# Rows of the chosen tokens fetched by indirect DMAs instead of gathered by a product, in a two-layer mixture of experts

## The diff under test

The change touches the stage `Experts` alone, in both layers.

1. ScalarE's queue stores each quarter of `m.ht` to a buffer in HBM, `rows0` or `rows1` (tile token_rows), four stores of 512 KiB.
2. `m.pb` becomes part of `m.known`, 17 columns, the last of which is the token's own number. `places_tensor`, four products of 17 columns, gives each of the 128 slots its probabilities and its token's number. `places_vector` copies the number as an integer to `m.place`, the number and the slot's own probability to `m.gate`.
3. Pair 0 is gathered by the product as before (`first_gather_tensor`). For pairs 1 to 7, GpSimd issues one indirect DMA each (`rows_pool`): row `place[p]` of the stored tokens, 4 KiB, to partition p of `m.xr` (tile rows). `gather_tensor` then has eight transposes of 128x128 in place of the product. There is one `m.xr`; the fetch for pair i waits for the transposes of pair i - 1.
4. `m.pg`, its transposes and ScalarE's copy go; `give_vector` makes `m.pt` directly, by comparing `m.tok` (the token number along the row, by a running sum once per layer) with the slot's token and multiplying by its probability.
5. `NRING` is 17. Two buffers are added, which lie in `m.ht`; loads 15 and 16 wait for the end of the first gather and for the four stores, and load 17 is the first to wait for a weight's use. A last part of the diff, in `build`, only puts `rows_pool` into GpSimd's stream.

The diff, cut to its core:

```diff
...
 SLOPES = [2.0 ** (-8.0 * (h + 1) / 4) for h in range(4)]
-NRING = 15
+NRING = 17
 LEVELS = 6
...
         self.layer, self.name = layer, f"e{layer}"
-        ring = at.sb("experts" + L, [P, NRING - 2, 2, FF])
+        ring = at.sb("experts" + L, [P, NRING - 4, 2, FF])
         self.ht = at.sb("h_tm" + L, [P, NT, D])
-        self.pb = at.sb("probs" + L, [P, NT, NE])
+        self.known = at.sb("probs" + L, [P, NT, NE + 1])
+        self.pb = self.known[:, :, 0:NE]
         self.sl = at.sb("slots" + L, [P, NT, NE])
-        self.pet = at.sb("probs_e" + L, [NE, T])
         self.wk = k.W[0:NE, 0, :, :].rearrange("p (s k) c -> p s (k c)", s=2)
...
         self.pm = at.sb("pick" + L, [P, NT, 2, CAP])
-        self.pg = at.sb("give" + L, [P, NT, 2, CAP])
         self.pt = at.sb("give_t" + L, [P, T])
+        self.tok = at.sb("tokens" + L, [P, T])
+        self.xr = at.sb("rows" + L, [P, D])
+        self.place = k.nc.alloc_sbuf_tensor_at("place" + L, [P, 1], mybir.dt.uint32, offset=at.next)
+        at.next += 32
+        self.gate = at.sb("gate" + L, [P, 2, 2])
         self.hst = at.sb("hs_t" + L, [P, 2, 4, P])
...
         self.xs = k.W[:, 1, :, :]
-        self.ring = [ring[:, n, :, :] for n in range(NRING - 2)]
+        self.ring = [ring[:, n, :, :] for n in range(NRING - 4)]
         self.ring += [k.H[:, 4 * n:4 * n + 4, :].rearrange("p (k c) t -> p k (c t)", k=2) for n in range(2)]
+        self.ring += [self.ht[:, 2 * n:2 * n + 2, :] for n in range(2)]
         self.hs = k.SQ
...
             k.nc.sync.wait_ge(*k.at(m.used(n - NRING)))
+        elif n >= NRING - 2:
+            k.nc.sync.wait_ge(*k.at(f"{m.name}.gather0.1"))
+            for q in (2 * (n - NRING + 2), 2 * (n - NRING + 2) + 1):
+                k.nc.sync.wait_ge(*k.at(f"{m.name}.kept{q}"))
         unit_sync(k, m, n)
...
                                scale=m.rs[:, n:n + 1]), f"{name}.ht{n}.{h}")
+        s.dma_start(k.a[f"rows{m.layer}"][n * P:(n + 1) * P, :], m.ht[:, n, :]).then_inc(*k.up(f"{name}.rows{n}", f"{name}.kept{n}", 16))
...
     k.vec(v.tensor_tensor(pr, pr, SM[:, 0:NT].unsqueeze(2).broadcast_to([P, NT, NE]), ALU.subtract), f"{name}.centred")
-    k.vec(v.memset(m.pet[:, :], 1.0))
+    k.vec(v.memset(m.pt[:, :], 1.0))
     v.wait_ge(*k.at(f"{name}.exp"))
...
     k.vec(v.tensor_tensor(pr, pr, SM[:, 8:8 + NT].unsqueeze(2).broadcast_to([P, NT, NE]), ALU.mult), f"{name}.softmax")
+    k.vec(v.tensor_tensor_scan(m.tok[:, :], m.pt[:, :], m.pt[:, :], -1.0, ALU.mult, ALU.add))
+    for n in range(NT):
+        k.vec(v.tensor_copy(m.known[:, n, NE:NE + 1], k.con("dist", 384 - P * n, 1)))
     v.wait_ge(*k.at(f"{name}.probs"))
...
     k.vec(v.tensor_scalar(wk[:, 1, :], wk[:, 0, :], -1.0, None, ALU.is_equal))
-    k.vec(v.tensor_tensor_scan(wk[:, 0, :], m.pet[:, :], wk[:, 1, :], 0.0, ALU.mult, ALU.add))
+    k.vec(v.tensor_tensor_scan(wk[:, 0, :], m.pt[0:NE, :], wk[:, 1, :], 0.0, ALU.mult, ALU.add))
     k.vec(v.tensor_tensor(wk[:, 0, :], wk[:, 0, :], wk[:, 1, :], ALU.mult), f"{name}.ranks")
...
+def places_tensor(k, m, i):
+    t = k.nc.tensor
+    t.wait_ge(*k.at(f"{m.name}.pick{i}"))
+    for n in range(NT):
+        ins = k.mm(k.bank[7][:, 0:NE + 1], m.pm[:, n, :, :].rearrange("p e c -> p (e c)"), m.known[:, n, :], n == 0, n == NT - 1)
+    ins.then_inc(*k.up("tensor", f"{m.name}.found{i}"))
+def places_vector(k, m, i):
+    v, b, g = k.nc.vector, k.bank[7], m.gate[:, i % 2, :]
+    v.wait_ge(*k.at(f"{m.name}.found{i}"))
+    k.vec(v.tensor_copy(m.place[:, :], b[:, NE:NE + 1]), f"{m.name}.place{i}")
+    k.vec(v.tensor_copy(g[:, 0:1], b[:, NE:NE + 1]))
+    for e, r in enumerate(HALVES):
+        k.vec(v.tensor_copy(g[r, 1:2], b[r, 2 * i + e:2 * i + e + 1]), f"{m.name}.gate{i}" if e else None)
 def give_vector(k, m, i):
-    po = m.pb[:, :, 2 * i:2 * i + 2].unsqueeze(3).broadcast_to([P, NT, 2, CAP])
-    k.vec(k.nc.vector.tensor_tensor(m.pg[:, :, :, :], m.pm[:, :, :, :], po, ALU.mult), f"{m.name}.give{i}")
-def gather_tensor(k, m, i, h):
+    g = m.gate[:, i % 2, :]
+    k.vec(k.nc.vector.tensor_scalar(m.pt[:, :], m.tok[:, :], g[:, 0:1], g[:, 1:2], ALU.is_equal, ALU.mult), f"{m.name}.pt{i}")
+def rows_pool(k, m):
+    g = k.nc.gpsimd
+    for n in range(NT):
+        g.wait_ge(*k.at(f"{m.name}.kept{n}"))
+    for i in range(1, NPAIR):
+        g.wait_ge(*k.at(f"{m.name}.place{i}"))
+        if i > 1:
+            g.wait_ge(*k.at(f"{m.name}.gather{i - 1}.1"))
+        g.indirect_dma_start(m.xr[:, :], None, k.a[f"rows{m.layer}"], bass.IndirectOffsetOnAxis(m.place[:, 0:1], 0)).then_inc(
+            *k.up(f"{m.name}.found_rows", f"{m.name}.xr{i}", 16))
+def first_gather_tensor(k, m, h):
     t, bank = k.nc.tensor, k.bank
-    t.wait_ge(*k.at(f"{m.name}.pick{i}"))
+    t.wait_ge(*k.at(f"{m.name}.pick0"))
+    if h:
+        t.wait_ge(*k.at(f"{m.name}.gate0"))
     for c in range(4 * h, 4 * h + 4):
         for n in range(NT):
-            ins = k.mm(bank[6 + c // 4][:, (c % 4) * P:(c % 4 + 1) * P], m.ht[:, n, c * P:(c + 1) * P], m.pm[:, n, :, :],
+            ins = k.mm(bank[6 + h][:, (c % 4) * P:(c % 4 + 1) * P], m.ht[:, n, c * P:(c + 1) * P], m.pm[:, n, :, :],
                        n == 0, n == NT - 1)
-        if c % 4 == 3:
-            ins.then_inc(*k.up("tensor", f"{m.name}.gather{i}.{c // 4}"))
+    ins.then_inc(*k.up("tensor", f"{m.name}.gather0.{h}"))
+def gather_tensor(k, m, i, h):
+    t, bank = k.nc.tensor, k.bank
+    t.wait_ge(*k.at(f"{m.name}.xr{i}"))
+    t.wait_ge(*k.at(f"{m.name}.gate{i}"))
+    for c in range(4 * h, 4 * h + 4):
+        ins = k.turn(bank[6 + h][:, (c % 4) * P:(c % 4 + 1) * P], m.xr[:, c * P:(c + 1) * P])
+    ins.then_inc(*k.up("tensor", f"{m.name}.gather{i}.{h}"))
...
     route_tensor(k, m)
-    gather_tensor(k, m, 0, 0)
-    gather_tensor(k, m, 0, 1)
+    places_tensor(k, m, 0)
+    first_gather_tensor(k, m, 0)
+    first_gather_tensor(k, m, 1)
     for i in range(NPAIR):
         t.wait_ge(*k.at(f"{m.name}.xs{i}.1"))
+        if i + 1 < NPAIR:
+            places_tensor(k, m, i + 1)
         up_tensor(k, m, i, 0)
...
             scatter_tensor(k, m, i - 1)
-        t.wait_ge(*k.at(f"{m.name}.give{i}"))
-        for n in range(NT):
-            ins = k.turn(bank[7][:, n * P:(n + 1) * P], m.pg[:, n, :, :].rearrange("p e c -> p (e c)"))
-        ins.then_inc(*k.up("tensor", f"{m.name}.given{i}"))
         up_tensor(k, m, i, 1)
...
         if i + 1 < NPAIR:
-            t.wait_ge(*k.at(f"{m.name}.pt{i}"))
             gather_tensor(k, m, i + 1, 1)
...
     pick_vector(k, m, 0)
-    give_vector(k, m, 0)
+    places_vector(k, m, 0)
+    v.wait_ge(*k.at(f"{m.name}.gather0.1"))
+    pick_vector(k, m, 1)
     for i in range(NPAIR):
         if i + 1 < NPAIR:
-            v.wait_ge(*k.at(f"{m.name}.gather{i}.1"))
-            pick_vector(k, m, i + 1)
+            places_vector(k, m, i + 1)
+        if i + 2 < NPAIR:
+            pick_vector(k, m, i + 2)
         up_vector(k, m, i, 0)
...
             scatter_vector(k, m, i - 1)
-        if i + 1 < NPAIR:
-            v.wait_ge(*k.at(f"{m.name}.given{i}"))
-            give_vector(k, m, i + 1)
+        give_vector(k, m, i)
         up_vector(k, m, i, 1)
...
         up_scalar(k, m, i, 0)
-        s.wait_ge(*k.at(f"{m.name}.given{i}"))
-        k.act(s.copy(m.pt[:, :], k.bank[7][:, :]), f"{m.name}.pt{i}")
         up_scalar(k, m, i, 1)
...
+    for m in (experts0, experts1):
+        rows_pool(k, m)
     p, out = nc.sync, a["out"].rearrange("p (k t) -> p k t", k=KD)
...
         a["gates"] = nc.dram_tensor("merge_gates", (4 * KD, P, T), F32, kind="Internal").ap()
+        for layer in range(2):
+            a[f"rows{layer}"] = nc.dram_tensor(f"token_rows{layer}", (T, D), F32, kind="Internal").ap()
         a["out"] = nc.dram_tensor("out_0", (P, KD * T), F32, kind="ExternalOutput").ap()
```

4 lines of the change are left out of this document (2 added, 2 removed).

## The program it belongs to

```python
def _ec_moe(h, router, w1, w3, w2):
    bsz, n, _ = h.shape                          # 1, 512 tokens, 1024 features
    cap = EC_CAPACITY * n // N_EXPERTS           # 64 tokens for each of 16 experts
    probs = jax.nn.softmax(jnp.einsum('bnd,de->ben', h, router).astype(jnp.float32), axis=1)
    gates, idx = lax.top_k(probs, cap)
    bidx = jnp.arange(bsz)[:, None, None]
    xs = h[bidx, idx]
    a = jnp.einsum('becd,edf->becf', xs, w1)
    g = jnp.einsum('becd,edf->becf', xs, w3)
    y = jnp.einsum('becf,efd->becd', jax.nn.silu(a) * g, w2) * gates[..., None].astype(h.dtype)
    return jnp.zeros_like(h).at[bidx, idx].add(y)
```

## The kernel as it stood

| | us |
|---|---|
| median of 3 runs | 2473.7 |
| lowest and highest | 2468.04, 2473.74 |
| the profiled execution | not given beside its span; the median is 9.5 above the span |
| span of the profiled execution | 2464.2 |
| TensorE busy | 2299.2 (93%) |
| VectorE busy | 944.2 (38%) |
| ScalarE busy | 496.8 (20%) |
| moved by DMA | 557.00 MB, mean 226 GB/s |
| chain that ended last | TensorE 80%, VectorE 13%, ScalarE 3%, DMA 3% |

### One profiled run, no edit

One profiled execution on the slowest core, in us unless ns is written; L12 is line 12 of the kernel. 1 busy time (PEld: TensorE's weight loads), 2 busy tenths in 40 slices (PEclk: granted clock), 3 DMA queues, 4 the chain that ended last, 5 costly groups with the idle time before them and its releaser, 6 DMA issues.

```text
span 2464.2 us, 30598 instructions
## 1 busy us (share of the span) xinstructions
PE 2299.2 (93%) x12972; PEld 1162.4 (47%) x12972; DVE 944.2 (38%) x1668; ACT 496.8 (20%) x885; POOL 0.2 (0%) x4
## 2 busy tenths in 40 slices
PE   6999999799999998988799999999999999999697
PEld 1354345444444443436444444436885447644445
DVE  4648653301111113675211111126762446323474
ACT  1357100211111112021211111111112321113501
POOL 0000000000000000000000000000000000000000
PEclk9999999899999999999899999999999999999899
DMA  7613425499999993661799999972221221122151
GB/s 279 225 35 103 154 94 189 196 422 421 421 421 421 421 421 149 229 245 56 305 421 421 420 422 422 420 295 86 86 101 53 78 70 37 41 83 73 52 188 69
DMA packets 97012, 557.00 MB, mean 226 GB/s; under 512 B 13577, under 2 KB 14089, under 8 KB 40363
## 3 DMA queue, kind: packets, MB, share of 16 engines
q1 hardware_dynamic: 90432, 538.77, 55.7%
q10 hardware_dynamic: 6444, 16.28, 1.7%
HBM read 544.53 MB, written 10.49 MB: 225 GB/s over the span
## 4 chain that ended last, share of the span: by engine, by line
PE 80%; DVE 13%; ACT 3%; DMA 3%; issue 1%; ACTq 0%; SPq 0%; DVEq 0%
PE bank L215 78%; DMA fast_w<-in_w_in 2%; PE bank L218 2%; DVE residual L1589 1%; DMA wmod<-in_w_mod 1%; DVE wring L1494 0%; DVE squares L1555 0%; DVE max L1493 0%; ACT scores_t L3042 0%; ACT squares L1549 0%; DVE fast_s L1955 0%; DVE fast_s L1954 0%; DVE fast_s L1956 0%; DVE fast_s L1953 0%; DVE residual L536 0%
## 5 line engine op out<-in xcount | busy, mean ns | idle before, releaser
L215 PE MATMUL bank<-normed,wring 128*128 128x512 f32 (+2 forms) x1392 | 580.5, 604 | 3.9 <-ACT normed L1766 2.1
L215 PE MATMUL bank<-experts,wring 128*64 128x512 f32 x1792 | 393.1, 593 | 4.2 <-ACT wring L1529 4.2
L215 PEld LDWEIGHTS bank<-normed,wring 128*128 128x128 f32 (+1 forms) x1392 | 229.5, 182 | 284.9 <-issue 277.4
L1555 DVE TENSOR_TENSOR squares<-squares,bank 128x512 f32<-128x512 f32 x32 | 22.0, 688 | 651.0 <-ACT squares L1549 651.0
L215 PEld LDWEIGHTS bank<-experts,wring 128*64 128x64 f32 x1792 | 127.2, 137 | 253.6 <-issue 249.1
L215 PE MATMUL bank<-experts,hs_t 128*64 128x512 f32 x896 | 209.4, 594 | 1.5 <-ACT hs_t L1570 1.5
L215 PE MATMUL bank<-give_t,y 128*128 128x512 f32 x256 | 128.6, 621 | 10.2 <-DVE residual L1589 5.9
L215 PEld LDWEIGHTS bank<-experts,hs_t 128*64 128x64 f32 x896 | 67.3, 137 | 123.3 <-issue 119.9
L215 PE MATMUL bank<-pick,h_tm 128*128 128x128 f32 x1024 | 122.2, 279 | 2.4 <-DVE pick L1506 2.4
L215 PEld LDWEIGHTS bank<-pick,h_tm 128*128 128x128 f32 x1024 | 119.5, 196 | 2.6 <-issue 2.6
L1589 DVE SCALAR_TENSOR_TENSOR residual<-bank,mods,residual 128x512 f32<-128x512 f32 x128 | 96.0, 750 | 56.9 <-PE bank L215 51.2
(11 more groups left out here) (568 smaller groups left out, 2403.3 us busy)
## 6 DMA issues: line engine op xcount, KB each, us to landing
experts<-in_exp_w SPq DMA_DIRECT2D x336, 1024.0 KB, 18.1
normed<-in_exp_w SPq DMA_DIRECT2D x48, 1024.0 KB, 18.8
wring<-in_w_in SPq DMA_DIRECT2D x52, 512.0 KB, 3.7
wmod<-in_w_mod SPq DMA_DIRECT2D x16, 1024.0 KB, 7.5
residual<-in_w_mod SPq DMA_DIRECT2D x16, 1024.0 KB, 5.8
cf_wmod<-in_w_mod SPq DMA_DIRECT2D x16, 1024.0 KB, 5.7
fast_w<-in_w_in SPq DMA_DIRECT2D x30, 512.0 KB, 4.2
wring<-in_cf_w SPq DMA_DIRECT2D x20, 512.0 KB, 3.5
```

The costliest lines, as they stand in the source:

```text
L215: return self.nc.tensor.matmul(out, lhsT, rhs, start=start, stop=stop, skip_group_check=True)
L1555: k.vec(v.tensor_tensor(m.hs[:, e, :], m.hs[:, e, :], k.bank[3 - 2 * e][:, :], ALU.mult), f"{m.name}.hs{i}.{e}")
```

## A guess before measuring

TensorE sets the pace until the transfers' lead is used up, then transfers bind. Gathers +8.7 us per layer, less earlier starts (2.6, 3.5) and reserves (2.9, 2.7), give +5.7 on 2473.7: 2479.4 us, range 2465 to 2493.

## On the chip

Run time stayed within half a per cent, up by 0.48%.

The time after is 2479.36 us (median; 2477.48 to 2491.36), that of before, measured beside it, 2469.32 us (2462.18 to 2473.74). The ratio is 1.0048 with a 95% interval of 1.0031 to 1.0064: the change makes the kernel slower by 0.48%, 11.8 us, and at least by the 0.3% that a measurement of it can tell. The forecast was 2479.4 us in a range of 2465 to 2493, and 0.45 for slower by over 0.3%. The absolute time is nearly exact, but partly by luck: the forecast added 5.7 us to a median of 2473.7, and the wider set of runs puts before at 2469.3. The change itself costs 10 to 12 us, about twice the forecast.

What follows compares the result with a forecast made beforehand.

Steps and rivals of the forecast that it cites:

- What bounds the kernel: Expert pairs: TensorE sets the pace, but a pair's loads take 59.8 us against 58.5, hidden by a shrinking lead.
- the reserve: End of each layer: last load lands 2.9 us (layer 0) and 2.7 us (layer 1) before the last quarter needs it.
- TensorE's savings: Pairs one to seven: down product starts 4.0 us earlier, TensorE's pair falls from 58.5 to 54.9 us, 25 us per layer.
- The price of a fetch: Seven gathers per layer on full DMA engines: each costs its bytes, 1.245 us, 8.7 us per layer.
- the stores hide: Before the expert stream: four row stores add 5 us of transfers, which fall where the engines are nearly idle.
- The start of the stream: Layer start: two more buffers let loads go out after the first gather; load 17 lands 2.6 and 3.5 us earlier.
- The time outside the span: Whole kernel: median 2473.7 us lies 9.5 above the span of 2464.2, a distance left unchanged.
- Dear: Rival, gathers: an indirect row costs more than its bytes; at 2.1 us each 12 us more, 2491; chance 0.33.
- free gathers: Rival: two queues move more than one, so seven gathers cost nothing, 2462; chance of over 0.3% faster 0.11.
- queued fetches: Rival, pairs: gathers wait behind all loads issued ahead, 5 us in each of ten pairs, 2525; chance 0.04.
- A lower clock while TensorE waits: Rival, later pairs and layer end: clock falls during waits for weights, up to 5 us per layer, 2489; chance 0.08.
- long waits decide: TensorE's clock: long waits decide between 1.2 and 2.4 GHz, and the waits ahead are short.

Runs made afterwards that it cites:

- short_rows: The changed kernel with each indirect fetch moving 512 B a row instead of 4 KiB, the rest zeros; 0.9997 of before, 2469.2 us.
- plain_rows: The changed kernel with each indirect fetch replaced by a plain DMA of the same bytes, always the first 128 tokens' rows; 1.0051 of before, 2486.7 us.
- no_stores: The changed kernel without the row stores and the waits for them, fetching as many bytes from a weight tensor instead; 1.0049 of before, 2481.7 us.
- early_before: The kernel before the change, its first up product waiting at its start for only half of the scaled tokens; 0.9979 of before, 2463.0 us.
- warm_before: The kernel before the change plus eleven unread products on TensorE while it waits for the ranks; 0.9997 of before.

## Looking back

### Why the prediction was right and wrong

**What bounds the kernel: right.** The transfers were the slower stream behind a shrinking lead, and with TensorE's pair at 55.07 us (forecast 54.9) nearly all of the 25 us per layer is lost again, in layer 0 17.2 us in the waits for weights and 6.8 in 13.7 us at the low clock. The layer ends a landing plus 3.79 us (forecast 3.5), the reserve is gone: 6.46 - 3.79 = 2.7 us in layer 0 and 2.5 in layer 1, against 2.9 and 2.7.

**TensorE's savings: right.** The down product starts 4.0 us after the first hidden transpose, where it took 8.2; forecast was 4.0 less, and 4.15 came:

```profile
628.89 0.66 PE L218 MATMUL bank<-consts,squares 128*128 128x128 f32 x4
...
632.91 3.65 PE L215 MATMUL bank<-normed,hs_t 128*64 128x512 f32 x16 [1.25 <-ACT hs_t L1626]
```

**The price of a fetch: right**, 1.24 us by short_rows and 1.19 by plain_rows against 1.245, and the stores hide.

**The start of the stream: wrong, and it is the whole miss on the change.** The step gave load 17 a landing 2.6 and 3.5 us earlier. In after it lands 3.3 us later in layer 0 and 0.3 earlier in layer 1; in plain_rows 1.3 and 0.1 later. The rows of after:

```profile
471.53 0.60 PE L218 MATMUL bank<-consts,wring 16*128 16x16 f32 x4 [11.47 <-DVE wring L1510]
473.34 1.86 PE L215 MATMUL bank<-probs,pick 128*128 128x17 f32 x8 [1.20 <-DVE pick L1519]
475.04 9.74 PE L215 MATMUL bank<-pick,h_tm 128*128 128x128 f32 x64
486.86 1.89 PE L215 MATMUL bank<-probs,pick 128*128 128x17 f32 x8 [2.08 <-ACT wring L1585]
488.68 24.98 PE L215 MATMUL bank<-experts,wring 128*64 128x512 f32 x104
```

Three parts. The eight small records take 1.70 us up to the gather's start, not 1.0: I priced them at 0.12 each from records at full clock, and the clock is 0.50 here. The gather takes 9.7 us here (8.7 to 9.8 in the other variants without a filler), not 8.75, since more of it lies at the low clock. So load 15 goes out at 33.3 to 33.7 on the layer's clock instead of 485.1 - 453.04 = 32.1. And I had not counted that a second group of small records, pair 1's, stands ahead of the first up product (the order's listing shows it at the head of each pair): the up product starts 4 us later than before, not 1.8, load 17 is issued at 38.2 instead of 36, and the first fetch, 489.9 in the trace, goes ahead of it. That fetch is 1.24 us of load 17's delay, but no part of the miss, since the forecast's 8.7 us holds it already. By this the typical layer ends 5.0 us later instead of 3.2 and 2.5, 10 in all, inside the 7.7 to 15.8 of the interval. The profile of after has 2.9 us more in layer 0: the clock is low there for 6.8 us from 486.8, as the small records start after a pause of 2.08, and into the first up products. So load 17 goes out at 41.3 there. Of the other kernels only layer 0 of no_stores shows this at that length.

**The time outside the span: wrong.** I left 9.5 us beside the span of before. Execution and span of after are 2478.3 and 2477.0, 1.3 us apart, and so they are in nearly every execution here (five of early_before's have 1.5 to 2.7). So before's profiled execution had 2465.5, near the low end of its times, and the base of 2473.7 lay 4.4 above the median of the wider set. The two errors, a base 4 us too high and a change 4 to 6 too small, cancelled.

**The rivals.** Dear and free gathers, and queued fetches, fall by the runs above. A lower clock while TensorE waits: at the waits for weights, 23 in layer 0, it stays at 1.00 (780 to 840, above). But it does fall, in four stretches of 3.4 us at 0.50 in the two layers, such as 688.2 to 691.6, just after the down product's start at 687.98. By where they begin the mechanism is another than the rival's: not the waits for weights but the place between up and down product, with its two pauses of 0.62 and 1.25 us around transposes, which the change opened by taking the gather's products out of there. The first of the four stands ahead of TensorE's first wait for a weight, at 714.8 in pair 4, and from there on the transfers bind, so the clock costs little: the one at 930.5 delays products that end before the last load lands. The Trainium skill (TensorE: Matmul & The Clock Gate, HAM oscillation) tells of a loop in which the clock fell at every wait for the next slice, and the waits there were some 3 to 5 us. Here the waits for weights are 2.0 us at most, and no run tests longer ones. The forecast's reading that long waits decide falls with warm_before, where the long wait was filled and the clock fell all the same.

```profile
688.20:691.60 3.40, 3.40 (x10) 0.96 (x8) 0.00 (x0) 1.59 (x4) 0.00 (x0) 0.50 1.02 424
```

What stays open is why the clock falls at some down products and not at the others: of 16 in after, at four. Open too is what does it, the pauses or the transposes between them. In pairs 0 to 6 of the change 4.0 us pass between the up and the down product, and all work in them is transposes; no run here fills the pauses with transposes, or puts products in the place of the transposes alone.

### What to carry to other kernels

Where a stage hides its transfers behind a lead built up before it, find out how much of the lead is left at the end of the stage before taking work off the busy engine. What is left is all that such a saving can earn, and any byte put on the same DMA engines in exchange is paid in full. Price the start of such a stage with as much care as its body, instruction by instruction and at the clock its own rows show, since every us by which the first loads slip comes out at the end; and find out which event they hang on, since moving another one earns nothing. Letting the first product wait for half of its operand cost three lines and gained 0.2% where a redesign of the gather lost 0.5%.
